# Norms of a two-layer diffusion backbone cut into blocks of tokens and moved among the feed-forward's units

## What was changed

A norm is cut into renewals of one block of tokens each. A stage of its own keeps only the first block behind a mixer and the last block behind a feed-forward; the other blocks' steps are placed at fixed units of `hidden`: a mixer's later blocks in the first block's units, a feed-forward block in the next block's units. VectorE's and ScalarE's loops over the units become Python loops (22 units written out). The squares of all eight feature tiles of a block are kept (in the place of y) and summed by TensorE in one go between two units. x is loaded and stored by GpSimd's queue; x and y lie in the h regions and change in place, and the roots stay in PSUM. For norm(0) the load of x, the squares and the root come ahead of the first modulation. The squares' sums of `project_back` lie elsewhere, and the second slot for raw weights of the last block's `project_back` goes to the one slot that the other blocks use.

```diff
+        class Renewal:
+            def __init__(self, layer, is_ffn, span, has_y, x_at, y_at):
+                self.is_ffn, self.has_y, self.x_at, self.y_at = is_ffn, has_y, x_at, y_at
+                self.a, self.b = span
+                self.n = self.b - self.a
+                self.layer, self.gate = layer, 5 if is_ffn else 2
+                self.pre_layer = layer + is_ffn if has_y else 0
+                self.pre = (0 if is_ffn or not has_y else 3) if self.pre_layer < DEPTH else None
+                self.index = len(RENEWALS)
+                self.grown = sum(r.has_y for r in RENEWALS)
+                self.given = sum(r.pre is not None for r in RENEWALS)
+                self.summed = layer + (len(blocks(0)) if layer else 0) + (1 + sum(
+                    r.is_ffn and r.layer == layer for r in RENEWALS) if is_ffn else 0)
+                RENEWALS.append(self)
+            def x(self, k):
+                return region(self.x_at, KD, N)[:, k, self.a:self.b]
+            def y(self, k):
+                return region(self.y_at, KD, N)[:, k, self.a:self.b]
+            def y_root(self):
+                at = 4 * BANK + (0 if self.is_ffn else self.a - first_token(self.layer, True))
+                return psum[:, at:at + self.n]
+            def x_root(self):
+                at = (7 if self.has_y else 5) * BANK
+                return psum[:, at:at + self.n]
+        RENEWALS = []
...
+        def alone(i):
+            if i == 0:
+                return RENEWALS[0]
+            return renewals((i - 1) // 2, False)[0] if i % 2 else renewals((i - 1) // 2, True)[-1]
...
+        class Weave:
+            def __init__(self, r, first, per):
+                units = -(-KD // per)
+                self.r, self.y_rooted = r, first
+                self.grow = {k: first + 1 + k // per for k in range(KD)}
+                self.square = {k: u + 1 for k, u in self.grow.items()}
+                self.x_summed = first + units + 3
+                self.scale = {k: self.x_summed + 1 + k // per for k in range(KD)}
+                self.round = {k: u + 1 for k, u in self.scale.items()}
+                self.rest = {k: u + 2 for k, u in self.scale.items()}
+                assert (self.rest if r.pre is not None else self.square)[KD - 1] < KH
+        def woven(l, block):
+            j = block[0] - blocks(l)[0][0]
+            if j:
+                return [Weave(renewals(l, True)[j - 1], 1, 3 if block[2] == FFN_T else 2)]
+            return [Weave(r, 1 + 9 * i, 3 if r.n == FFN_T else 4) for i, r in enumerate(renewals(l, False)[1:])]
...
+        def squares_at(block):
+            return (Y1, Y1 + N) if block is None else (H_HI, H_HI + N)
...
-            second = w_at + 5 * size if block is None else H_HI + 2 * N if block[1] + block[2] == N else w_at
+            second = w_at + 5 * size if block is None else w_at
             return [w_at, second], [w_at + (1 + i) * size for i in range(2)], [w_at + (3 + i) * size for i in range(2)]
         assert W_AT + 5 * UNIT <= ARENA
-        assert R_A + 2 * N + 6 * KD * P <= Y1
+        assert Y1 + 2 * N + 6 * KD * P <= MIX_HI
         WF = [[W_AT + (3 * half + i) * KD * P for i in range(3)] for half in range(2)]
...
+                sum_x(RENEWALS[0])
+            def sum_x(r):
+                for k in range(KD):
+                    pe.wait_ge(sem("sq_ready"), r.given * KD + k + 1)
+                    for c in range(0, r.n, BANK):
+                        w = min(BANK, r.n - c)
+                        last = mm(r.x_root()[:, c:c + w], ones[:], r.y(k)[:, c:c + w], start=(k == 0), stop=(k == KD - 1))
+                last.then_inc(sem("x_summed"), 1)
+            def sum_y(r):
+                a, b = (r.a, r.b) if r.is_ffn else (first_token(r.layer, True), N)
+                total = region(squares_at(r.is_ffn or None)[0], N)
+                for c in range(a, b, BANK):
+                    w = min(BANK, b - c)
+                    last = mm(psum[:, 4 * BANK + c - a:4 * BANK + c - a + w], ones[:], total[:, c:c + w], start=True, stop=True)
+                last.then_inc(sem("y_summed"), 1)
...
+                def units(start, end):
+                    with pe.Fori(start, end) as u:
+                        for half in range(2):
+                            w = [region_r(at, KD, P) for at in WF[half][1:]]
+                            pe.wait_ge(sem(f"wf_ready{half}"), index * KH + u + 2)
+                            pe.wait_ge(sem("up_done" if half else "silu_done"), index * KH + u + 1)
+                            for k in range(KD):
+                                last = mm3(bank(half, n), [x[:, k, :] for x in w], [x[:, k, t0:t0 + n] for x in h],
+                                           start=(k == 0), stop=(k == KD - 1))
+                            last.then_inc(sem("up_made" if half else "gate_made"), 1)
+                done = 0
+                for w_ in woven(l, block):
+                    r = w_.r
+                    if r.is_ffn:
+                        sum_y(r)
+                    if r.pre is not None:
+                        units(done, w_.x_summed)
+                        done = w_.x_summed
+                        pe.wait_ge(sem("h_normed"), r.given * KD)
+                        sum_x(r)
+                units(done, KH)
...
+                for k in range(KD):
+                    square(RENEWALS[0], k)
+                root(RENEWALS[0].x_root(), "x_summed", 0, "x_root")
+            def root(r_at, summed, count, name):
+                act.wait_ge(sem(summed), count + 1)
+                activation(r_at, r_at, ACT.Ln, scale=1.0 / D, bias=eps[:, 0:1])
+                act.drain()
+                activation(r_at, r_at, ACT.Exp, scale=-0.5).then_inc(sem(name), 1)
+            def square(r, k):
+                if r.has_y:
+                    act.wait_ge(sem("x_new"), r.grown * KD + k + 1)
+                else:
+                    act.wait_ge(sem(f"x_in{k // 2}"), 16)
+                activation(r.y(k), r.x(k), ACT.Square).then_inc(sem("sq_ready"), 1)
+            def round_h(r, k):
+                act.wait_ge(sem("h_normed"), r.given * KD + k + 1)
+                m = mods_v[:, r.pre_layer]
+                for st, a, b in streams(r.a, r.b):
+                    last = activation(region_r(H_HI, KD, N)[:, k, a:b], region(R_H, KD, N)[:, k, a:b], ACT.Identity,
+                                      bias=m[:, r.pre, k, st:st + 1])
...
                 part(0, 0)
                 part(0, 1)
                 activation(silu_warm[:], eps[:], ACT.Silu)
-                with act.Fori(1, KH) as u:
+                def renew(u):
+                    for w in woven(l, block):
+                        r = w.r
+                        if r.is_ffn and w.y_rooted == u:
+                            root(r.y_root(), "y_summed", r.summed, "y_root")
+                        if r.pre is not None:
+                            for k in steps_at(w.square, u):
+                                square(r, k)
+                            if w.x_summed == u:
+                                root(r.x_root(), "x_summed", r.given, "x_root")
+                            for k in steps_at(w.round, u):
+                                round_h(r, k)
+                for u in range(1, KH):
                     part(u, 0)
                     gate(u - 1)
+                    renew(u - 1)
                     part(u, 1)
                     product_part(u - 1)
                 gate(KH - 1)
                 product_part(KH - 1)
+                renew(KH - 1)
...
+            def grow(r, ks):
+                dve.wait_ge(sem("y_root"), r.summed + 1)
+                for k in ks:
+                    v.tensor_tensor(r.y(k), r.y(k), r.y_root(), ALU.mult)
+                dve.drain()
+                for k in ks:
+                    dve.wait_ge(sem(f"x_in{k // 2}"), 16 * (r.index + 1))
+                    for st, a, b in streams(r.a, r.b):
+                        x = region(r.x_at, KD, N)[:, k, a:b]
+                        last = v.scalar_tensor_tensor(out=x, in0=region(r.y_at, KD, N)[:, k, a:b],
+                                                      scalar=mods_v[:, r.layer, r.gate, k, st:st + 1], in1=x,
+                                                      op0=ALU.mult, op1=ALU.add)
+                    last.then_inc(sem("x_new"), 1)
+            def scale_h(r, k):
+                if k == 0:
+                    dve.wait_ge(sem("x_root"), r.given + 1)
+                    if r.has_y:
+                        dve.wait_ge(sem("x_out"), 16 * KD * (r.grown + 1))
+                scale = mods_v[:, r.pre_layer, r.pre + 1, k]
+                for st, a, b in streams(r.a, r.b):
+                    last = v.scalar_tensor_tensor(out=region(R_H, KD, N)[:, k, a:b], in0=region(r.x_at, KD, N)[:, k, a:b],
+                                                  scalar=scale[:, st:st + 1], in1=r.x_root()[:, a - r.a:b - r.a],
+                                                  op0=ALU.mult, op1=ALU.mult)
```

(180 more changed lines are left out.)

## The computation

```python
def rms_norm(x, g):
    y = x * lax.rsqrt(jnp.mean(x * x, axis=-1, keepdims=True) + RMS_EPS)
    return y * g
def modulate(h, shift, scale):
    return h * (1.0 + scale) + shift
for l in range(DEPTH):
    hl = modulate(rms_norm(xl, g[0]), mod_l[0], mod_l[1])         # xc, hc likewise for the context
    mc, ml = hybrid_mixer(hc, hl, ...)
    xl = xl + mod_l[2] * rms_norm(ml, g[1])
    hl = modulate(rms_norm(xl, g[2]), mod_l[3], mod_l[4])
    xl = xl + mod_l[5] * rms_norm(swiglu(hl, ffn_w_in[l], ffn_w_out[l]), g[3])
```

## Where the time went without the edit

| what | value |
|---|---|
| median of 3 runs | 4256.82 us (4252.58 to 4256.87) |
| the profiled execution's own time, and its span | 4259.33 us, 4257.5 us |
| busy share of the span: PE, DVE, ACT, POOL | 84%, 40%, 36%, 10% |
| mean granted TensorE clock | 0.916 |
| PE's longest wait for DVE in the stretch of norm(0), norm(1), norm(2), norm(3) | 35.6, 36.4, 35.6, 29.7 us |
| PE's waits for the squares (L1136) in the stretch of norm(1), norm(2), norm(3) | 14.1, 13.7, 10.7 us |
| stretch 1310 to 1550 us (units of 512 tokens): PE, DVE, ACT busy of 240 us | 237.64, 79.96, 68.72 us |
| stretch 2080 to 2210 us (units of 256 tokens): PE, DVE, ACT busy of 130 us | 124.65, 66.20, 56.70 us |

### Profiler output for the unedited kernel

One profiled execution on the slowest core, in us unless ns is written; L12 is line 12 of the kernel. 1 busy time (PEld: TensorE's weight loads), 2 busy tenths in 40 slices (PEclk: granted clock), 3 DMA queues, 4 the chain that ended last, 5 costly groups with the idle time before them and its releaser, 6 DMA issues. The chain is left out here.

```text
span 4257.5 us, 57016 instructions
## 1 busy us (share of the span) xinstructions
PE 3582.9 (84%) x20824; PEld 2944.2 (69%) x20824; DVE 1722.4 (40%) x2318; ACT 1547.5 (36%) x2573; POOL 417.1 (10%) x770
## 2 busy tenths in 40 slices
PE   3998786986777999999986899777885859999997
PEld 2997454774556877887885899444774748787875
DVE  3111654776334322332345211565775253322323
ACT  3111454775233322232334111455775242222222
POOL 0000462221000000000000000453221000000000
PEclk7999886998898999999998999878997889999998
DMA  4123421004222322332455222521003133222323
GB/s 171 60 89 139 166 61 46 8 7 152 105 103 81 96 84 89 97 95 82 127 158 192 67 79 87 219 60 53 8 7 128 40 128 98 83 95 89 99 91 126
DMA packets 144052, 400.90 MB, mean 94 GB/s; under 512 B 14864, under 2 KB 79056, under 8 KB 137552
## 3 DMA queue, kind: packets, MB, share of 16 engines
q1 hardware_dynamic: 123216, 371.45, 26.5%
q10 hardware_dynamic: 20736, 28.18, 1.9%
HBM read 337.32 MB, written 57.02 MB: 93 GB/s over the span
## 5 line engine op out<-in xcount | busy, mean ns | idle before, releaser
L715 PE MATMUL psum<-part,part 128*128 128x512 f32 (+2 forms) x4240 | 1515.7, 357 | 229.7 <-DVE part L1607 226.4
L716 PE MATMUL psum<-part,part 128*128 128x512 f32 (+2 forms) x4240 | 1508.9, 356 | 0.0
L717 PE MATMUL psum<-part,part 128*128 128x512 f32 (+2 forms) x4240 | 1507.2, 355 | 0.0
L715 PEld LDWEIGHTS psum<-part,part 128*128 128x128 f32 x4240 | 807.1, 190 | 334.2 <-issue 236.6
L1607 DVE TENSOR_TENSOR part<-region,part 128x1024 fp32r<-128x1024 f32 (+4 forms) x446 | 548.5, 1231 | 1163.0 <-ACT part L1504 627.1
L716 PEld LDWEIGHTS psum<-part,part 128*128 128x128 f32 x4240 | 807.6, 190 | 93.8
L717 PEld LDWEIGHTS psum<-part,part 128*128 128x128 f32 x4240 | 806.8, 190 | 94.2
L1504 ACT CAST part<-region 128x1024 fp32r<-128x1024 f32 x220 | 230.6, 1048 | 562.6 <-PE psum L717 504.2
L1933 DVE TENSOR_REDUCE region<-psum 128x1 f32<-128x1280 f32 (+1 forms) x216 | 295.3, 1370 | 168.6 <-PE psum L961 168.6
L1387 ACT ACTIVATE region<-psum,region 128x1280 f32<-128x1280 f32 (+1 forms) x216 | 266.7, 1235 | 92.0 <-DVE region L1933 91.7
L1477 ACT CAST part<-region 128x1408 fp32r<-128x1408 f32 (+1 forms) x96 | 126.7, 1320 | 415.4 <-PE psum L717 203.0
(11 more groups left out here) (213 smaller groups left out, 3046.2 us busy)
## 6 DMA issues: line engine op xcount, KB each, us to landing
region<-in_ffn_in SPq DMA_DIRECT2D x220, 512.0 KB, 3.6
region<-in_ffn_out SPq DMA_DIRECT2D x80, 704.0 KB, 4.0
region<-in_ada_w SPq DMA_DIRECT2D x14, 2048.0 KB, 9.6
proj<-region ACTq DMA_DIRECT2D x16, 1720.0 KB, 11.4
region<-proj SPq DMA_DIRECT2D x20, 1376.0 KB, 9.0
region<-in_w_in SPq DMA_DIRECT2D x16, 1376.0 KB, 7.3
region<-in_ada_w SPq DMA_DIRECT2D x20, 1024.0 KB, 6.5
region<-proj SPq DMA_DIRECT2D x116, 128.0 KB, 2.2
```

The source lines that it names most:

```text
L715: mm(out, a[0], b[0], start=start, stop=False)
L716: mm(out, a[0], b[1], start=False, stop=False)
L717: return mm(out, a[1], b[0], start=False, stop=stop)
```

## Forecast, written ahead of the run

TensorE was taken as the bound inside the units and as standing still around the norms. 123 us saved at the norms less 93 given back left 30 us saved: 4227 us, range 4195 to 4262.

## Timing with the edit

The edit hardly moved the run time (-0.47%).

The changed kernel takes 4238.42 us (median of 5 runs, 4224.71 to 4240.33) against 4256.82 us before (5 runs, 4252.58 to 4259.84): a ratio of 0.9953 (of the means of the runs) with a 95% interval of 0.9936 to 0.997. The profiled execution took 4224.71 us, its span is 4222.9 us, and it is the quickest of the five; the others have spans of 4234 to 4239 us. PE is busy for 85% of the span, DVE for 41%, ACT for 38%, POOL for 12%; the mean granted clock is 0.924.

What follows compares the result with a forecast made beforehand.

Steps and rivals of the forecast that it cites:

- Norms behind the mixers: Norms after each layer's mixer: with one block left, layer 0's falls to 47 us (28 saved), layer 1's to 43 (18).
- Norm between the layers, of 256 tokens: Norm after layer 0's feed-forward: TensorE's standstill falls from about 74 us to 29 with 256 tokens left, 45 saved.
- First norm: Norm at the kernel's start, scaling 28 us after the modulation is known: 20 us saved, x's load delaying modulation a little.
- Last norm: Norm at the kernel's end: TensorE's standstill falls from about 32 us to 20, 12 saved.
- TensorE's woven sums: Between feed-forward units: about 78 products of 512 columns on TensorE, at most 42 us, taken as 36 us lost.
- stalls in the 256-token units: Units where VectorE is already half busy: about 3 us of woven work each may stall TensorE, 12 us lost.
- The lost slot: Layer 0's last project_back, one raw slot: low parts 7.14 us apart against 3.90; 14 halves at 3.2 us more, 45 us lost.
- The strongest way to be slower: Woven steps ahead of next weights' parts stall TensorE 1.2 us in nearly all of some 57 units: 4283 us; slower, chance 0.14.

## Looking back

### Why the prediction was right on the whole, and which of its terms were off

The prediction was 4227 us in a range of 4195 to 4262, faster, by 123 us saved around the norms less 93 us given back. It came out at 4238.4 us, a gain of 18.4 us where 30 was foreseen. The main cause of the measured outcome is that the norms' stages, in which TensorE stands still, shrank by 110.6 us (95.9 us because only one block's tokens are left in four of them, 14.7 us because the first norm's load, squares and root come ahead of the modulation), and that 94 us of it were given back at two places: 50.5 us in the project_back of layer 0's last block, which lost its second slot for raw weights, and 43.5 us in the feed-forward's units, which now hold the other blocks' steps. With the weaving alone undone, so that each of these four norms is a stage of all tokens again, they take 220.6 us again (216.8 before) and the kernel 4289.0 us; with the second slot alone put back it takes 4187.4 us.

Point by point, by stages of the two traces:

- *Norms behind the mixers* (28 and 18 us foreseen): 27.6 and 19.1 us. VectorE's time fell with the tokens, and the roots, the handover and the next weights stayed, as the prediction had it.
- *Norm between the layers, of 256 tokens* (45 us foreseen): 39.8 us. The step that was too large: the forecast counted only tokens and roots. VectorE waited 4.54 us for x. In this kernel the load of x starts only when TensorE has summed y's squares, which lie in x's place (2321.07 us), and it ran while two weight loads of 1376 KB, issued at 2319.78 us, were landing: 256 KB took 8.9 us, where 704 KB of weights took 4.0 us on the median of their 80 loads. The Trainium skill's page "DMA: Bandwidth & Descriptors", section "Issuing engines are not separate DMA queues", says that transfers started from different engines' queues share the same 16 DMA engines and interleave; the trace agrees, as x comes from GpSimd's queue, the weights from SyncE's, and between 2319 and 2332 us the core moved 311 GB/s on the mean. That this wait falls away without the weight loads was not tried.
- *First norm* (20 us foreseen, "since x's load delays the modulation a little"): 14.7 us. The norm's own stage lost 28.3 us, but the modulation ended 13.6 us later, not a little. Its weights were issued 6.7 us later, behind two constants whose issue took 7.18 us (1.26 us before) while x's 5 MB moved, and the last of them landed 8.4 us later (39.4 us against 31.0). The rest is order: the products stand behind 19.9 us of x's sums on TensorE, so that all four groups of them, 7.08 us, were still to run at 39.96 us, where before only the last, of 1.92 us, ran once its weights had landed. This is read from the two traces; neither was undone in a run.
- *Last norm* (12 us foreseen): 9.4 us.
- *TensorE's woven sums* (36 us foreseen) *and stalls in the 256-token units* (12 us): 43.5 us together, against 48. In the three stages of 512-token units that hold sums of x, 24.9 us, without new waits; 18.4 us in the units of 256 tokens, where TensorE's waits for VectorE grew by about 10.6 us; 4.6 us of its waits there follow the two roots on ScalarE, which the forecast did not name. With seven eighths of the woven sums of x left out, the 512-token units came back to within 0.8 to 2.3 us of their old length, the 256-token units only from 163.3 to 159.8 us (144.9 before).
- *The lost slot* (45 us foreseen): 50.5 us. The mechanism was right and the size a little low: the low parts came 7.49 us apart on average, not 7.14 as one pair in a 512-token block suggested. The step is the load, the rounding and the subtraction in turn, and the load took 3.9 to 5.3 us; ScalarE's rounding waited for it 14 times of 16. The Trainium skill's page "Perfetto Trace Analysis", section "Optimization Strategy", reads a gap that repeats on the engine that should be saturated as a possible sign of too little room for the next tile. The trace agrees: TensorE waits 16 times for 47.9 us, and once, for 9.3 us, when the slot is back.
- *The strongest way to be slower* (stalls of 1.2 us in nearly all of some 57 units, 4283 us) did not come: in the units of 512 tokens, where VectorE had been busy for a third of the time, TensorE has no new wait. Stalls came only in the units of 256 tokens, where VectorE had already been busy for half of it.

The whole of these terms is 16.7 us saved in the profiled execution, where 30 were foreseen: 12.4 us less from the norms and 5.5 us more for the slot, less 4.5 us that the units cost below their estimate. That execution as a whole is 34.6 us shorter than the one of before, nearer to the forecast; that is luck, since 18.0 us of it lie in stages that the change does not touch.

### What to carry to other kernels

Moving work off a serial stage into a loop bound by another engine pays by the tokens that leave the serial path, and what it costs is to be summed per loop from that loop's own slack: here the bound engine's share of the moved work counted in full, the other engines' only in the loop where one of them had been busy for half of the time. Look at what the move does to buffers elsewhere as well: here a slot given up for it cost nearly half of the gain in a stage that has nothing to do with norms, and half-empty tiles of the short block had room for it. Whether one weight slot is enough was decided here by load plus rounding plus subtraction (7.5 us on the mean) against the products that hide it: about 7.5 us at 512 tokens, where TensorE waits at the start of the stage alone, and 3.9 us at 256.

### What the runs showed of the hardware that was not expected

Issuing a transfer can itself take long: with x's 5 MB on GpSimd's queue, SyncE took 7.18 us to issue two constants of 64 KB (4.33 us for the last one) that took 1.26 us before, and so held up the modulation's weights behind them. That x's load is what did it was not tried alone.

Executions of this kernel on one core lie further apart than those of before, 15.6 us against 7.3 us over five runs each. In the profiles, stages that the change does not touch differ too, and the granted clock goes with them: finish of layer 0 took 85.6, 87.2, 90.8 and 90.8 us in four profiles of the same code, at a mean granted clock of 0.68, 0.66, 0.63 and 0.63 (88.5 us at 0.64 before). The quickest of the five runs of the changed kernel had a mean clock of 0.924, the others 0.920 to 0.921. What sets the clock apart between executions is open.
